# Eight modulation partials moved from ret_out and k_d to retention's values and gate, with the token sums in one run

## Chip, cores, metric

The kernel runs on one core of one Trainium2 chip. The metric is the time of the device for one execution in microseconds: 1294.65, the median of three runs (1294.34 to 1294.73).

## What is computed

One layer of a hybrid network over 128 context tokens and 512 latent tokens, 640 in all, with a model width of 1024. Cut to what matters here:

```python
shift1, scale1, gate1, shift2, scale2, gate2 = jnp.split(silu(cvec) @ w_ada + b_ada, 6, axis=-1)
h = rmsnorm(x, norm1_g) * (1.0 + scale1) + shift1
q_r, k_r, v_r, g_r, q_d, k_d, v_d, gates = split_projection(h @ w_in)
branch_r = (silu(g_r) * head_group_norm(retention(q_r, k_r, v_r))) @ w_ret_out
branch_d = rmsnorm(diff_attention(q_d, k_d, v_d)) @ w_diff_out
x = x + gate1 * ((gate_r * branch_r + gate_d * branch_d) @ w_o)
h2 = rmsnorm(x, norm2_g) * (1.0 + scale2) + shift2
x = x + gate2 * ((silu(h2 @ w_ffn_gate) * (h2 @ w_ffn_up)) @ w_ffn_down)
```

The modulation (the first line) is made once for the context's and once for the latents' conditioning vector. Its last four parts, gate1 to gate2, are not wanted until attention begins.

## The kernel before

**Products.** Every large product is made in float32 precision from high and low parts: ScalarE copies a weight tile to a rounded high part (`act_split`, L421), VectorE subtracts to get the low part (`dve_split`, L426), and TensorE adds three products of the parts. The projections run as phases one after another in the order of `PHASES`: qk_r, v_r, g_r, gate_r, ret_out, q_d, gate_d, k_d, v_d, diff_out, w_o and then the feed-forward net. A phase has units (i, par); a unit is one weight tile of 1 MB, of which two are buffered. There are three kinds of phase. `pe_T_unit` (qk_r, gate_r, ret_out, k_d, diff_out) makes results with channels on the partitions (L462). `pe_wide` (v_r, g_r, v_d and others) makes them with tokens on the partitions (L499); its group i of 512 columns takes the two units (i, 0) and (i, 1), which add up in the same banks. `pe_seven` (q_d, gate_d and the feed-forward's up units) makes a two by two block product from seven products of sums of blocks (L736). For the seven, GpSimd sums weight blocks (`weight_sums`, L1031 to L1045), ScalarE and VectorE split them (L758, L768), and VectorE adds the seven results up (`seven_sums`, L2253 to L2265).

**Modulation partials.** The last four parts are not made as one matrix product but in 16 partials of 256 columns (i, par of four phases). For one partial GpSimd's queue loads two halves of 512 KB (`load_ada`, L973; a half's load waits until VectorE is done with that half of the partial before), VectorE multiplies and adds them up over the eight blocks of rows, for two conditioning vectors (`ada_partial`: two plain products, L1927, and 14 multiply-adds, L1930), and TensorE sums over the partitions with a column of ones (`sums_over_partitions`, L448), behind the last product of the unit that the partial belongs to and ahead of that unit's signal. ScalarE copies the sums out (L1574), in ret_out VectorE (L2199). `ADA_FIRST` names the four phases that carry partials: gate_r, ret_out, k_d, v_d. The last partial of ret_out (`LATE_SUMS`) is carried over into q_d's first two units. `ada_home` says which of two sets of buffers a partial uses.

**Token sums.** For the seven products of q_d and gate_d the sums of token blocks are needed too. GpSimd makes them in ten additions of 128 x 1280 (`add_token_terms`, L1065), each waiting for the one before: two behind the loads of gate_r's partials, and two behind the loads of each ret_out partial. They are not wanted before q_d.

**Order of work.** Every engine runs its own list in order, and semaphores tie the lists. On VectorE, gate_r's last two units have the split for the unit ahead and then a partial. In retention's values and gate (v_r, g_r) VectorE only splits weights; at their start it still rotates the last keys (L2103 to L2108), and GpSimd then weighs the first queries and places the first states (L1001, L1005). `weight_sums` has one wait ahead of the third sum (L1038) for the first unit of q_d and of gate_d: until TensorE has finished all units before. The sum's buffer is the upper end of a weight buffer that only the phase before q_d uses.

Of the kernel before, what the change touches and what calls it, by code (L numbers as in the profile page):

```python
# [36 lines left out]
KT = D // P  # L37
# [70 lines left out]
ADA_FIRST = {"gate_r": 0, "ret_out": 4, "k_d": 8, "v_d": 12}  # L108
TURN_AFTER = {1: 0, 2: 1, 4: 2, 6: 3}
LATE_SUMS = ("ret_out", 1, 1)  # L110
# [69 lines left out]
def build(nc, a, o):  # L180

    with ExitStack() as ctx:
# [226 lines left out]
        ada_last = sem("ada_last")  # L409
# [28 lines left out]
        def ada_home(name, i, par):  # L438

            at_keys = name == "k_d" or (name == "v_d" and isinstance(i, int) and (i, par) == (0, 0))  # L440
            return (ada_b_k, ada_acc_k) if at_keys else (ada_b, ada_acc)
# [24 lines left out]
        def pe_T_unit(pe, name, i, par, hi, lo, split=None):  # L466

            for j in range(2):
                for k in range(KT):
                    if split and par == 0 and j == 0:  # L470
                        pe.wait_ge(split[0], split[1] + k + 1)
                    last = T_products(pe, par, j, k, hi, lo)
                if name in ADA_FIRST and j == 1 and (name, i, par) != LATE_SUMS:
                    last = pe_ada_sums(pe, name, i, par)
                last.then_inc(mm_done, 1)
# [5 lines left out]
        def pe_wide(pe, name, hi, lo, kt=KT, split=None, between=None):  # L481
# [3 lines left out]
            def wait_free(i, t):  # L485

                if i == 0 and t in (0, LAT_TILES - 1):
                    e, val = BEFORE[name][t // (LAT_TILES - 1)]
                    pe.wait_ge(freed[e], val)
                if i == 1 and t >= LAT_TILES - 1:  # L490
                    pe.wait_ge(freed[r], START[name][r] + t + 1)
                if i == 1 and name in ADA_FIRST and t == 0:
                    pe.wait_ge(ada_copied, 2)
# [9 lines left out]
            for i in range(COUNT[name] // 2):  # L503
                for par in range(2):
# [31 lines left out]
                    if name in ADA_FIRST:  # L536
                        if i == 1 and par == 0:
                            pe.wait_ge(freed[r], START[name][r] + TILES)
                        pe.wait_ge(ada_step, i * 32 + (16 * (ADA_FIRST[name] + par) + 32))
                        last = sums_over_partitions(pe, par, bank(ada_wide_bank(i, par), 4), ada_home(name, i, par)[1])  # L540
# [168 lines left out]
        def pe_seven(pe, name, i, par):  # L709

            n, first = seven_index(name, i, par), is_first_of_sums(name, i, par)
            r, val = BEFORE[name][par]
            pe.wait_ge(freed[r], val)
            if i:
                pe.wait_ge(freed["dve"], freed_after(name, i, par, 1) - 4)
            banks = [bank(4 * par + b, HALF) for b in (0, 1, 2, 3, 0, 1, 0)]
            sums0 = 0 if name in GATED else 4
            for p in range(SEVEN):
                if p < SEVEN - 1:
                    pe.wait_ge(seven_l, (SEVEN - 1) * n + p + 1)  # L720
                else:
                    pe.wait_ge(w_lo_done, unit_of(name, i, par) + 1)
                if first and p == T1:
                    pe.wait_ge(x_sum_l, sums0 + 1)
                if first and p == B22:
                    pe.wait_ge(x_sum_l, sums0 + 4)
                if p == T2:
                    pe.wait_ge(seven_copy, n + 1)
                if p == T4:
                    pe.wait_ge(seven_read, 5 * n + 1)  # L730
                if p == T3:
                    pe.wait_ge(seven_read, 5 * n + 2)
                x_hi, x_lo = of_tokens(name, p, True), of_tokens(name, p, False)
                for k in range(KH):
                    for m, (w, x) in enumerate(((seven_lo, x_hi), (seven_hi, x_lo), (seven_hi, x_hi))):
                        last = pe.matmul(banks[p], w[:, p, k, :], x[:, k, :], start=(k == 0 and m == 0),  # L736
                                         stop=(k == KH - 1 and m == 2))
                if p < SEVEN - 1:
                    last.then_inc(seven_mm, 1)
                else:  # L740
                    last.then_inc(mm_done, 2)
                if (name, i, par, p) == ("q_d", 0, 1, B22):
                    pe_ada_sums(pe, *LATE_SUMS).then_inc(ada_last, 1)

# [206 lines left out]
        def _(pool):  # L951
# [33 lines left out]

            with pool.Fori(0, 2) as i:
# [23 lines left out]
            place_ends()  # L1010
            with pool.Fori(0, RH - 1) as h:
# [9 lines left out]
            def weight_sums(name, i, par):  # L1021
# [14 lines left out]
                if (i, par) == (0, 0):  # L1036
# [33 lines left out]
            add_token_terms(0, 2)  # L1070
            for i in range(2):
                for par in range(2):
                    load_ada("ret_out", i, par)
                    add_token_terms(2 + 4 * i + 2 * par, 4 + 4 * i + 2 * par)

            for n, unit in enumerate(gated_units):
                if n == 2:
                    pool.wait_ge(ada_step, 16 * 9)
# [4 lines left out]
            load_ada("k_d", 0, 0)  # L1083
            following = [("k_d", 0, 1), ("k_d", 1, 0), ("k_d", 1, 1), ("v_d", 0, 0)]
            for n, (i, par) in enumerate(((0, 0), (0, 1), (1, 0), (1, 1))):
                load_ada(*following[n])
# [44 lines left out]
        def _(pe):  # L1131
# [122 lines left out]
            pe.wait_ge(rope_done, 4 + AHEAD)  # L1254
            keys_and_scores(0)
# [21 lines left out]
            def scores(n):  # L1277
# [8 lines left out]
                if n == 2:  # L1286
                    pe.wait_ge(ada_copied, 4)
# [106 lines left out]
        def _(act):  # L1394
# [159 lines left out]
            def dense_wide(name, evacuate, peel=False, following=None, groups=None):  # L1554

                groups = groups or COUNT[name] // 2
                for i in range(groups):
# [3 lines left out]
                    if name in ADA_FIRST:  # L1561
                        act.wait_ge(mm_done, 2 * unit_of(name, i, 0) + 2 + AHEAD)
                        copy_ada(name, i, 0, bank(ada_wide_bank(i, 0), 4)).then_inc(ada_copied, 1)
# [114 lines left out]
            def swap_queries(n):  # L1678
# [4 lines left out]
                if n == 1:  # L1683
                    act.wait_ge(ada_last, 1)
# [227 lines left out]
        def _(dve):  # L1912
# [171 lines left out]
            def dense_wide(name, evacuate, following=None):  # L2084

                groups = COUNT[name] // 2
                for i in range(groups):
                    for par in range(2):
# [4 lines left out]
                        if name == "v_d" and not (i == groups - 1 and par == 1):  # L2093
                            ada_partial(name, i + par, 1 - par)
                    evacuate(i)
# [24 lines left out]
            rotate_first(1, 1)  # L2120
            dense_wide("v_r", nothing)
# [74 lines left out]
            def copy_sums(i, par):  # L2196

                m = GATE1 + 4 * i + 2 * (ADA_FIRST["ret_out"] + par)
                dve.tensor_copy(mod[:, m:m + 2, :], bank(4 * par + 3, 4, HALF).rearrange("p (m s) -> p m s", s=2))  # L2199

            def gated_ret(i, par):

                for j in range(2):
                    dve.wait_ge(mm_done, ready("ret_out", i, par, j))
                    if j == 1 and ("ret_out", i, par) != LATE_SUMS:
                        copy_sums(i, par)
# [5 lines left out]
            ada_partial("ret_out", 0, 0)  # L2212
            gated_ret(0, 0)
            dve_split(dve, unit_of("ret_out", 0, 1) + 1, 0)
            ada_partial("ret_out", 0, 1)
# [3 lines left out]
            ada_partial("ret_out", 1, 0)  # L2219
# [48 lines left out]
            def gated_unit(n):  # L2268
# [6 lines left out]
                def after_first():  # L2275
# [4 lines left out]
                    elif n == 0:  # L2280
                        ada_partial(*LATE_SUMS, range(KT // 2))

# [11 lines left out]
                elif n == 0:  # L2294
                    ada_partial(*LATE_SUMS, range(KT // 2, KT))
                elif n == 1:
                    dve.wait_ge(ada_last, 1)
                    copy_sums(*LATE_SUMS[1:])
# [4 lines left out]
            ada_partial("k_d", 0, 0)  # L2303
# [3 lines left out]
            def during_rotation(i, par):  # L2307

                def work():
# [4 lines left out]
                    ada_partial("k_d", i + par, 1 - par)  # L2314
# [6 lines left out]
            def late_modulation():  # L2321

                dve.wait_ge(ada_copied, 4)
# [336 lines left out]
```

## Time and profile before

| | |
|---|---|
| median of three runs | 1294.65 us (1294.34 to 1294.73) |
| the profiled execution's own time | 1294.25 us |
| its span, first to last instruction | 1292.5 us |
| TensorE busy | 1249.9 us, 97% of the span |
| VectorE busy | 872.8 us, 68% |
| ScalarE, GpSimd busy | 512.8 us, 40%; 376.8 us, 29% |
| mean granted clock of TensorE | 0.996 |
| loads of half a partial, 512 KB | 4.1 us from issue to landing (median) |

In the views PE is TensorE's products, PEld its weight loads, DVE VectorE, ACT ScalarE, POOL GpSimd, SP the queue that loads weights; L1930 is line 1930 of the kernel. The stages in the trace: qk_r to 107 us, v_r to 162, g_r to 216, retention to 262, gate_r to 327, ret_out to 386, q_d to 441, gate_d to 496, k_d to 556, v_d to 616, attention to 737, then the rest. An instruction's duration runs from its issue to its end, so a wait for something that is no semaphore stands inside it; a wait for a semaphore stands in brackets as the idle time ahead of it.

### The profile page before, as it was taken

The numbers are of one execution on the slowest core, as the hardware profiler recorded it, in microseconds if no ns is written. First come the engines' busy times: TensorE is split into PE (matmuls) and PEld (weight loads), VectorE is DVE, ScalarE is ACT, GpSimd is POOL, SyncE is SP. The second block draws the span as 40 slices with busy tenths as digits, with TensorE's granted clock in tenths as the row PEclk, the third lists the DMA queues.
The fourth block names the chain that finished last, engine by engine and source line by source line (L and its number), as shares of the span: only waits on it lengthen the run. The fifth ranks groups of instructions, "written<-read, shape, count | busy, mean of one in ns | idle before, by whom it ended". The sixth has DMA issues, their size and how long they took to land.

```text
span 1292.5 us, 19497 instructions
## 1 busy us (share of the span) xinstructions
PE 1249.9 (97%) x7638; PEld 1141.0 (88%) x7638; DVE 872.8 (68%) x1393; ACT 512.8 (40%) x873; POOL 376.8 (29%) x291
## 2 busy tenths in 40 slices
PE   5999999999999999999999999999999999999997
PEld 2698888899999999988788899889998999889986
DVE  4654121487878797885799844479973889558966
ACT  5442233364123443213777622254431344313434
POOL 1002000312565441220799400005510445005400
PEclk9999999999999999999999999999999999999999
DMA  9634222143423336642200134311333123322222
GB/s 310 211 98 130 74 65 82 37 152 105 147 92 94 111 92 194 175 159 90 82 2 1 50 98 179 95 37 33 98 98 98 40 91 99 98 65 65 91 90 81
DMA packets 88054, 129.64 MB, mean 100 GB/s; under 512 B 3545, under 2 KB 64466, under 8 KB 87714
## 3 DMA queue, kind: packets, MB, share of 16 engines
q1 hardware_dynamic: 77024, 95.69, 23.3%
q0 software_dynamic: 8336, 29.58, 7.3%
q10 hardware_dynamic: 2610, 3.20, 1.0%
q8 instruction: 58, 0.95, 0.3%
q14 instruction: 26, 0.21, 0.1%
HBM read 117.43 MB, written 4.73 MB: 95 GB/s over the span
## 4 chain that ended last, share of the span: by engine, by line
PE 77%; DVE 7%; POOL 7%; ACT 3%; DMA 2%; issue 2%; SPq 0%; ACTq 0%; DVEq 0%; POOLq 0%
PE psum L499 28%; PE psum L736 24%; PE psum L462 17%; POOL probs L1102 3%; POOL probs L1108 3%; PE psum L1143 1%; DVE w_lo L426 1%; DMA ada_a<-in_w_ada 1%; DVE ada_acc L1930 1%; PE psum L654 1%; DVE seven_lo L768 1%; PE psum L448 1%; DMA ada_b_k<-in_w_ada 1%; ACT y_nat L1646 1%; PE psum L1251 1%
## 5 line engine op out<-in xcount | busy, mean ns | idle before, releaser
L426 DVE TENSOR_TENSOR w_lo<-w_raw,w_hi 128x2048 fp32r<-128x2048 f32 x49 | 118.2, 2413 | 161.7 <-ACT w_hi L421 158.5
L421 ACT ACTIVATE w_hi<-w_raw 128x2048 fp32r<-128x2048 f32 x49 | 93.6, 1909 | 149.1 <-PE psum L499 107.5
L768 DVE TENSOR_TENSOR seven_lo<-w_raw,seven_hi 128x512 fp32r<-128x512 f32 x140 | 119.0, 881 | 27.4 <-ACT seven_hi L758 27.4
L758 ACT ACTIVATE seven_hi<-w_raw 128x512 fp32r<-128x512 f32 x140 | 86.5, 627 | 127.7 <-PE psum L736 86.5
L499 PE MATMUL psum<-w_hi,hid 128*128 128x512 f32 x440 | 135.6, 389 | 0.0
L736 PE MATMUL psum<-h_hi,seven_lo 128*128 128x320 f32 x416 | 129.7, 312 | 2.1 <-DVE silu_g L2253 1.1
L736 PE MATMUL psum<-h_lo,seven_hi 128*128 128x320 f32 x416 | 129.3, 311 | 0.0
L736 PE MATMUL psum<-h_hi,seven_hi 128*128 128x320 f32 x416 | 129.3, 311 | 0.0
L499 PEld LDWEIGHTS psum<-w_hi,hid 128*128 128x128 f32 x440 | 82.6, 188 | 17.2
L462 PE MATMUL psum<-h_hi,w_lo 128*128 128x320 f32 x416 | 96.4, 313 | 0.3 <-DVE w_lo L426 0.3
L462 PE MATMUL psum<-h_lo,w_hi 128*128 128x320 f32 x416 | 94.8, 309 | 0.0
L462 PE MATMUL psum<-h_hi,w_hi 128*128 128x320 f32 x416 | 94.7, 309 | 0.0
L499 PE MATMUL psum<-w_lo,h_hi 128*128 128x512 f32 x240 | 94.1, 392 | 0.4 <-ACT mod L1574 0.4
L499 PE MATMUL psum<-w_hi,h_hi 128*128 128x512 f32 x240 | 93.5, 389 | 0.0
L499 PE MATMUL psum<-w_hi,h_lo 128*128 128x512 f32 x240 | 93.4, 389 | 0.0
L499 PE MATMUL psum<-w_lo,hid 128*128 128x512 f32 x220 | 86.0, 391 | 0.9 <-DVE w_lo L426 0.9
L1031 POOL TENSOR_TENSOR t_up<-w_raw 128x512 f32<-128x512 f32 x20 | 31.4, 1571 | 189.5 <-DMA w_raw<-in_w_ffn_gate 83.8
L736 PEld LDWEIGHTS psum<-h_hi,seven_lo 128*128 128x128 f32 x416 | 79.1, 190 | 2.6 <-issue 2.5
L736 PEld LDWEIGHTS psum<-h_lo,seven_hi 128*128 128x128 f32 x416 | 79.0, 190 | 0.1
L736 PEld LDWEIGHTS psum<-h_hi,seven_hi 128*128 128x128 f32 x416 | 78.8, 189 | 0.0
L736 PE MATMUL psum<-s_lo,seven_hi 128*128 128x320 f32 x240 | 74.2, 309 | 0.0
L736 PE MATMUL psum<-s_hi,seven_lo 128*128 128x320 f32 x240 | 74.2, 309 | 0.0
(358 smaller groups left out, 3189.0 us busy)
## 6 DMA issues: line engine op xcount, KB each, us to landing
w_raw<-in_w_in SPq DMA_DIRECT2D x32, 1024.0 KB, 5.5
ada_b<-in_w_ada POOLq DMA_DIRECT2D x22, 512.0 KB, 4.1
w_raw<-in_w_ffn_gate SPq DMA_DIRECT2D x11, 1024.0 KB, 5.4
w_raw<-in_w_ffn_up SPq DMA_DIRECT2D x11, 1024.0 KB, 5.3
ada_a<-in_w_ada SPq DMA_DIRECT2D x8, 1024.0 KB, 13.7
w_raw<-in_w_ffn_down SPq DMA_DIRECT2D x8, 1024.0 KB, 5.1
ada_b_k<-in_w_ada POOLq DMA_DIRECT2D x10, 512.0 KB, 4.1
w_raw<-in_w_ret_out SPq DMA_DIRECT2D x4, 1024.0 KB, 5.2
```

The costliest lines, as they stand in the source:

```text
L421: act.activation(w_hi[s][:, :, :], w_raw[s][:, :, :], ACT.Copy).then_inc(w_hi_done, 1)
L426: dve.tensor_tensor(w_lo[s][:, :, :], w_raw[s][:, :, :], w_hi[s][:, :, :].bitcast(F32), ALU.subtract).then_inc(w_lo_done, 1)
L448: last = pe.matmul(out[:, 2 * m + c:2 * m + c + 1], acc[:, slot, c, m * P:(m + 1) * P], ones_col[:, :], start=True, stop=True)
L462: last = pe.matmul(bank(4 * par + 2 * j + h, HALF), w[:, k, cs], x[:, k, h * HALF:(h + 1) * HALF], start=(k == 0 and n == 0), stop=(k == K ...
L499: last = pe.matmul(bank(WIDE_BANKS[i][t]), x[:, k, ts], wide(w, kk), start=(k == 0 and n == 0), stop=(k == kt - 1 and n == 2))
L654: last = pe.matmul(bank(2 * j + h, HALF), w[:, k, cs], x[:, k, h * HALF:(h + 1) * HALF], start=(k == 0 and n == 0), stop=(k == KT - 1 and ...
L736: last = pe.matmul(banks[p], w[:, p, k, :], x[:, k, :], start=(k == 0 and m == 0), stop=(k == KH - 1 and m == 2))
L758: done = act.activation(seven_hi[:, p, :, :], of_weights(p, name, i, par), ACT.Copy)
L768: done = dve.tensor_tensor(seven_lo[:, p, :, :], of_weights(p, name, i, par), seven_hi[:, p, :, :].bitcast(F32), ALU.subtract)
L1031: pool.tensor_tensor(t1[:, :, :], b12, b11, ALU.subtract).then_inc(seven_T, 1)
L1102: pool.tensor_scalar(p1, p1, sm[:, n % 8, 6:7], None, ALU.mult).then_inc(at_w, 1)
L1108: pool.tensor_tensor(p0, p0, p1, ALU.add).then_inc(at_a, 1)
```

## The change

The partials of ret_out go to v_r, those of k_d to g_r; `ADA_FIRST` gives the columns anew, all 16 partials stay. The first partial of v_r is loaded ahead of the swaps for the rotation and made on VectorE between the rotation of the last keys and the first split of v_r; each later one is made one unit ahead of the unit that sums it. In group 1 of v_r and g_r TensorE sums both partials behind unit (1, 0), and starts the group only when ScalarE has copied the two sums of group 0. The second and third of v_r's, and all of g_r's loads stand on GpSimd's queue behind the placing of the first states. ret_out and k_d carry nothing any more, nor does q_d. GpSimd makes the ten token sums in one run behind the last load of gate_r. Its wait ahead of the third weight sum stays for q_d's first unit alone. The load of the second rotation table moves one unit ahead, v_d's first load moves ahead of k_d's swaps, and the counts that other waits use follow. The third low part that is named in the change's few words (`weights_low(following, (T1, B22, T2))` behind the fourth addition of `seven_sums`) has no line in the diff.

```diff
-ADA_FIRST = {"gate_r": 0, "ret_out": 4, "k_d": 8, "v_d": 12}
+ADA_FIRST = {"v_r": 0, "g_r": 4, "gate_r": 8, "v_d": 12}
+ADA_WIDE = ("v_r", "g_r", "v_d")
-LATE_SUMS = ("ret_out", 1, 1)
...
         def ada_home(name, i, par):
-            at_keys = name == "k_d" or (name == "v_d" and isinstance(i, int) and (i, par) == (0, 0))
+            at_keys = name in ("v_r", "g_r") or (name == "v_d" and isinstance(i, int) and (i, par) == (0, 0))
...
         def pe_wide(pe, name, hi, lo, kt=KT, split=None, between=None):
                 if i == 1 and name in ADA_FIRST and t == 0:
-                    pe.wait_ge(ada_copied, 2)
+                    pe.wait_ge(ada_copied, 4 * ADA_WIDE.index(name) + 2)
+                if i == 0 and name == "g_r" and t == 0:
+                    pe.wait_ge(ada_copied, 4)
...
                         if i == 1 and par == 0:
                             pe.wait_ge(freed[r], START[name][r] + TILES)
-                        pe.wait_ge(ada_step, i * 32 + (16 * (ADA_FIRST[name] + par) + 32))
-                        last = sums_over_partitions(pe, par, bank(ada_wide_bank(i, par), 4), ada_home(name, i, par)[1])
+                        for slot in range(par, 2 - par if i else par + 1):
+                            pe.wait_ge(ada_step, i * 32 + (16 * (ADA_FIRST[name] + slot) + 32))
+                            last = sums_over_partitions(pe, slot, bank(ada_wide_bank(i, slot), 4), ada_home(name, i, slot)[1])
...
         def pe_seven(pe, name, i, par):
-                if (name, i, par, p) == ("q_d", 0, 1, B22):
-                    pe_ada_sums(pe, *LATE_SUMS).then_inc(ada_last, 1)
...
         def _(pool):
+            pool.wait_ge(n2t["h"]["lo"], KT)
+            load_ada("v_r", 0, 0)
             with pool.Fori(0, 2) as i:
                 for par in range(2):
                     swap_halves("qk_r", qk_r, P // 2, 0, 0, i, par)
...
             place_ends()
+            for i, par in ((0, 1), (1, 0), (1, 1)):
+                load_ada("v_r", i, par)
+            with pool.Fori(0, 2) as i:
+                for par in range(2):
+                    load_ada("g_r", i, par)
...
-                if (i, par) == (0, 0):
+                if (i, par) == (0, 0) and name != "gate_d":
                     pool.wait_ge(mm_done, 2 * unit + AHEAD)
                 pool.tensor_tensor(t2_sum[:, :, :], b22, t1[:, :, :], ALU.subtract).then_inc(seven_T, 1)
...
             with pool.Fori(0, 2) as i:
                 for par in range(2):
                     load_ada("gate_r", i, par)
-            add_token_terms(0, 2)
-            for i in range(2):
-                for par in range(2):
-                    load_ada("ret_out", i, par)
-                    add_token_terms(2 + 4 * i + 2 * par, 4 + 4 * i + 2 * par)
+            add_token_terms(0, len(terms))
             for n, unit in enumerate(gated_units):
-                if n == 2:
-                    pool.wait_ge(ada_step, 16 * 9)
+                if n == 1:
+                    pool.wait_ge(ada_step, 16 * 13)
                     pool.dma_start(rope_d[:, :, :], a["const_rope_diff"].rearrange("a p t -> p a t")).then_inc(ld_rope, 16)
...
-            load_ada("k_d", 0, 0)
-            following = [("k_d", 0, 1), ("k_d", 1, 0), ("k_d", 1, 1), ("v_d", 0, 0)]
-            for n, (i, par) in enumerate(((0, 0), (0, 1), (1, 0), (1, 1))):
-                load_ada(*following[n])
+            load_ada("v_d", 0, 0)
+            for i, par in ((0, 0), (0, 1), (1, 0), (1, 1)):
                 swap_halves("k_d", qk_d, P // 4, 8, DH, i, par, swapped_d)
...
+            pe.wait_ge(ada_copied, 8)
             keys_and_scores(0)
...
         def dense_wide(name, evacuate, peel=False, following=None, groups=None):
                         act.wait_ge(mm_done, 2 * unit_of(name, i, 0) + 2 + AHEAD)
-                        copy_ada(name, i, 0, bank(ada_wide_bank(i, 0), 4)).then_inc(ada_copied, 1)
+                        for slot in range(i + 1):
+                            copy_ada(name, i, slot, bank(ada_wide_bank(i, slot), 4)).then_inc(ada_copied, 1)
...
         def swap_queries(n):
-                if n == 1:
-                    act.wait_ge(ada_last, 1)
...
         def dense_wide(name, evacuate, following=None):
-                        if name == "v_d" and not (i == groups - 1 and par == 1):
+                        if name in ADA_FIRST and not (i == groups - 1 and par == 1):
                             ada_partial(name, i + par, 1 - par)
+                        elif name == "v_r":
+                            ada_partial("g_r", 0, 0)
...
             rotate_first(1, 1)
+            ada_partial("v_r", 0, 0)
             dense_wide("v_r", nothing)
             dense_wide("g_r", nothing)
...
-            ada_partial("ret_out", 0, 0)
...
-            ada_partial("ret_out", 0, 1)
...
-            ada_partial("ret_out", 1, 0)
...
         def gated_unit(n):
-                    elif n == 0:
-                        ada_partial(*LATE_SUMS, range(KT // 2))
...
-                elif n == 0:
-                    ada_partial(*LATE_SUMS, range(KT // 2, KT))
-                elif n == 1:
-                    dve.wait_ge(ada_last, 1)
-                    copy_sums(*LATE_SUMS[1:])
...
-            ada_partial("k_d", 0, 0)
...
-                    ada_partial("k_d", i + par, 1 - par)
...
         def late_modulation():
-                dve.wait_ge(ada_copied, 4)
+                dve.wait_ge(ada_copied, 12)
```

## Rows read from the trace of the kernel before

**Rows 1.** Windows by stage: busy us of each engine, TensorE's granted clock, DMA share, GB/s
```profile
357.00:400.00 43.00, 40.06 (x275) 39.82 (x276) 35.24 (x49) 13.28 (x18) 27.48 (x14) 1.00 0.28 86
400.00:512.00 112.00, 108.60 (x718) 107.61 (x719) 92.78 (x132) 43.72 (x67) 40.30 (x29) 0.97 0.42 123
```

**Rows 2.** Waits of TensorE, 340 to 620: us in total, times, longest
```profile
PE psum L736 <- DVE partial_gated L2256: 4.8, 2, 2.9
PE psum L736 <- DVE gate_d L2253: 1.0, 1, 1.0
...
PE psum L499 <- ACT mod L1574: 0.4, 1, 0.4
...
PE psum L448 <- DVE ada_acc_k L1930: 0.3, 1, 0.3
```

**Rows 3.** Timeline of TensorE: start us, duration us, engine, line, tiles, count, [idle before
```profile
399.87 0.38 PE L736 MATMUL psum<-h_sum_hi,seven_lo 128*128 128x320 f32 x1 [2.94 <-DVE partial_gated L2256]
...
454.86 0.39 PE L736 MATMUL psum<-h_sum_hi,seven_lo 128*128 128x320 f32 x1 [1.84 <-DVE partial_gated L2256]
```

**Rows 4.** Windows of 1 us behind the first of these stalls (granted clock third from last)
```profile
401.00:402.00 1.00, 1.00 (x6) 1.00 (x6) 1.00 (x3) 0.00 (x0) 0.00 (x0) 0.60 0.06 16
402.00:403.00 1.00, 1.00 (x6) 1.00 (x5) 0.97 (x2) 0.59 (x1) 0.00 (x0) 0.50 0.00 0
404.00:405.00 1.00, 1.00 (x7) 1.00 (x6) 1.00 (x2) 0.00 (x0) 0.00 (x0) 0.69 0.00 0
```

**Rows 5.** Timeline of VectorE in the first q_d unit
```profile
395.31 1.65 DVE L1927 TENSOR_SCALAR ada_acc<-ada_b,silu_c 128x256 f32<-128x256 f32 x2
396.88 2.45 DVE L1930 SCALAR_TENSOR_TENSOR ada_acc<-ada_b,silu_c,ada_acc 128x256 f32<-128x256 f32 x6
```

**Rows 6.** Timeline of GpSimd at the first gate_d unit
```profile
441.39 1.30 POOL L1038 TENSOR_TENSOR t_sum<-w_raw,t_gated 128x512 f32<-128x512 f32 x1 [10.35 <-PE psum L736]
```

**Rows 7.** Chain of work that ended last: start us, us, what
```profile
107.31 108.85 PE psum L499 x480
...
326.50 0.79 PE psum L448 x8
```

**Rows 8.** Timeline of VectorE, split for the second v_r unit
```profile
115.45 2.29 DVE L426 TENSOR_TENSOR w_lo<-w_raw,w_hi 128x2048 fp32r<-128x2048 f32 x1
```

**Rows 9.** Timeline of VectorE, last units of gate_r
```profile
315.05 4.49 DVE L426 TENSOR_TENSOR w_lo<-w_raw,w_hi 128x2048 fp32r<-128x2048 f32 x1 [5.07 <-ACT w_hi L421]
319.46 0.61 DVE L1927 TENSOR_SCALAR ada_acc<-ada_b,silu_c 128x256 f32<-128x256 f32 x2
319.99 5.62 DVE L1930 SCALAR_TENSOR_TENSOR ada_acc<-ada_b,silu_c,ada_acc 128x256 f32<-128x256 f32 x14
```

**Rows 10.** Timeline of GpSimd, 116 to 121
```profile
117.06 3.06 POOL L1001 TENSOR_TENSOR q_fb<-qk_r,w_q 128x512 f32<-128x512 f32 x2
120.08 0.73 POOL L1005 COPY state<-s_ends 128x256 f32<-128x256 f32 x2
```

**Rows 11.** Timeline of GpSimd, first two token sums
```profile
311.39 2.96 POOL L1065 TENSOR_TENSOR h_sum<-h_hi 128x1280 f32<-128x1280 f32 x1
314.42 2.97 POOL L1065 TENSOR_TENSOR h_sum<-h_sum,h_lo 128x1280 f32<-128x1280 f32 x1
```

**Rows 12.** Line 2356 of VectorE in groups (ns min/median/max); timeline at 719.5
```profile
L2356 DVE SCALAR_TENSOR_TENSOR probs<-probs,sm x31: 350/351/1394, 625.8 to 719.5; 128x128 f32<-128x128 f32 x31
...
719.52 1.27 POOL L1108 TENSOR_TENSOR probs<-probs 128x512 f32<-128x512 f32 x1
719.54 1.39 DVE L2356 SCALAR_TENSOR_TENSOR probs<-probs,sm 128x128 f32<-128x128 f32 x1
```

**Rows 13.** Timeline of VectorE and GpSimd, 871 to 876
```profile
871.10 2.48 DVE L2548 TENSOR_TENSOR s_sum<-s_sum,hf 128x1280 f32<-128x1280 f32 x1
...
872.31 2.44 POOL L1033 TENSOR_TENSOR w_raw<-w_raw 128x512 f32<-128x512 f32 x1
...
873.50 2.59 DVE L2549 TENSOR_TENSOR hf<-hf 128x1280 f32<-128x1280 f32 x1
```

More of the change, by code:

```diff
@@ L408, in build @@
         swap_q_in = [sem(f"swap_q_in{b}") for b in range(2)]
-        ada_last = sem("ada_last")
         h_sum_step, q_scaled, gate_row2_in = sem("h_sum_step"), sem("q_scaled"), sem("gate_row2_in")
@@ L472, in pe_T_unit @@
                     last = T_products(pe, par, j, k, hi, lo)
-                if name in ADA_FIRST and j == 1 and (name, i, par) != LATE_SUMS:
+                if name in ADA_FIRST and j == 1:
                     last = pe_ada_sums(pe, name, i, par)
@@ L1286, in scores @@
                 if n == 2:
-                    pe.wait_ge(ada_copied, 4)
+                    pe.wait_ge(ada_copied, 12)
                 if n >= 4:
@@ L2194, in low_of_h_sum @@
                 dve.tensor_tensor(h_sum_lo[n][:, :, :], h_sum[n][:, :, :], h_sum_hi[n][:, :, :].bitcast(F32), ALU.subtract).then_inc(x_sum_l, 1)
-            def copy_sums(i, par):
-                m = GATE1 + 4 * i + 2 * (ADA_FIRST["ret_out"] + par)
-                dve.tensor_copy(mod[:, m:m + 2, :], bank(4 * par + 3, 4, HALF).rearrange("p (m s) -> p m s", s=2))
             def gated_ret(i, par):
@@ L2204, in gated_ret @@
                     dve.wait_ge(mm_done, ready("ret_out", i, par, j))
-                    if j == 1 and ("ret_out", i, par) != LATE_SUMS:
-                        copy_sums(i, par)
                     x = one_tile(mixT, i * 4 + (2 * par + j))
```

## The prediction, made before any run of the changed kernel

> **What bounds the kernel now.** I read the page's busy line first (TensorE is busy 97% of the span), then the windows by stage, then TensorE's waits, then the timelines of the engines around each of them. TensorE sets the time nearly everywhere, so what a step is worth is what it adds to or takes from TensorE's idle time. In the two windows that hold the change's targets it stands still for 2.9 us of 43 and 3.4 us of 112 [rows 1]; in the second the granted clock also falls below 1. The waits name the causes [rows 2]: two waits of 4.8 us together for VectorE's read of a partial result (2.94 us ahead of 399.87 and 1.84 ahead of 454.86 [rows 3]), one of 1.0 just ahead of the second, and 0.3 for the first k_d partial. The clock costs extra: behind the long stall the 1 us windows grant 0.60, 0.50, 0.50 and 0.69, that is the lower level of 1.2 GHz [rows 4] (403 to 404 reads as 402 to 403 does), so 0.4 + 0.5 + 0.5 + 0.3 = 1.7 us are lost. Behind the second group of stalls, from 455 to 460, the same pattern stands once more, again 1.7.
>
> **What the change takes away.** *The late partial of ret_out.* In the first q_d unit VectorE runs half of a modulation partial (1.65 + 2.45 us) just where TensorE wants its partial result read [rows 5]. With the partial gone that read can start at 395.3, ahead of the 397 at which TensorE needs it. Gain 2.94 + 1.7 = 4.6. *The wait at the gate.* GpSimd waits 10.35 us for q_d's last unit before the first gate_d sum [rows 6]. That sum feeds ScalarE and VectorE low parts, VectorE comes late by some 3 us, and TensorE stalls twice. Freed, the sum runs at about 431, and the gate units should look like the later ones, which have no stall with the same rotation work. Gain 1.0 + 1.84 + 1.7 = 4.5. Late next is VectorE's rotation of the first queries; I leave up to 0.5 for it in the range. *k_d.* Its four partials go: 0.3. The partials in ret_out and k_d otherwise lay beside products, so their VectorE time buys nothing more. Sum of gains: 9.4.
>
> **What moves at no cost.** The eight sums of TensorE (0.79 each [rows 7]) only change place. Their sixteen loads move on GpSimd's queue: one pair ahead of the swaps, where GpSimd waits for retention's keys anyway, the others behind the first state copies, where it only waits for the heads. Per value or gate unit TensorE has 13.6 us (108.85 / 8) of products [rows 7], VectorE then 6.2 + 2.3 us, and one load lands in 4.1 us by the page; so every partial but the first is in time, with 2 us and more to spare. ScalarE's copies take the place of VectorE's. The query swap's wait for the late sums goes with them. The rotation table moves one unit ahead, and v_d's first load ahead of k_d's swaps, both beside products. The waits of the keys and scores on the copies are long met. The third low part has no line in the diff: it stays where it was.
>
> **What it adds, first place: the first partial of v_r.** It stands between the last rotation of the keys and the low split for the second v_r unit. Now that split runs at 115.45 for 2.29 us [rows 8], and TensorE gets to the unit at 107.31 + 13.6 = 120.9 [rows 7]: 3 us to spare, against a partial of 0.61 + 5.62 = 6.2 [rows 9]. Besides, the rotation that frees VectorE also frees GpSimd, whose two query products and two copies (3.06 + 0.73) run at 117 to 121 [rows 10]. For what the two engines do to each other see below: I take 2.9 of those 3.8 as added, since 0.9 of them was waiting or beside a fixed part (bounds 0 and 3.8). Partial done at 115.45 + 6.15 + 2.9 = 124.5, split at 126.7, TensorE resumes 5.8 later than now, of which 0.8 is its moved sum: 5.0, and a clock fall of 1.7, as in [rows 4] (bounds 0 and 3.4). *Before the third unit of v_r and of g_r* TensorE now waits for ScalarE's copy; v_d shows 0.4 for that wait [rows 2]: 0.7 for two.
>
> **What it adds, second place: all ten token sums in one run.** Before, GpSimd did them in pairs, each pair behind the loads of a ret_out partial. Now they follow the last gate_r load without a gap, from 311.4 on, at 2.97 us each [rows 11]. VectorE at that time has the split for ret_out and then gate_r's last partial, which ends at 325.61; TensorE takes it at 326.50 [rows 7, 9]: 0.9 us to spare. That partial now meets eight sums of GpSimd instead of none. What such a meeting costs: the split at 315.05 took 4.49 instead of 2.29, to 2.15 behind the end of the sum that ran [rows 9, 11], so it had waited for that whole instruction. A multiply-add with two SBUF inputs, the form of the partial, took 1.39 instead of 0.35 beside a GpSimd addition that had begun 0.02 earlier; it ended 0.14 behind it [rows 12]. And when both queues are full they take turns: VectorE's sum at 873.50 was issued behind its own predecessor, found GpSimd's instruction of 872.31 already waiting, and had to let it pass (2.59 instead of 1.49) [rows 13]. So each of the sixteen instructions of the partial waits for a whole token sum for as long as there are any. Worked out: the split ends at 319.5; eight sums are left, 8 x 2.97 = 23.8; in the seven gaps between them seven instructions of the partial run, 0.28 each (twice 0.14, for twice the columns), 2.0; then nine more at 5.62 / 14 = 0.40, 3.6. The partial is done at 348.9, and TensorE, which needs it at the end of gate_r's last unit, stands still for 22.4 us. Bounds: 0, if VectorE's queued instructions keep GpSimd out, and 24, if GpSimd never lets go. I take the turns, the only behaviour that [rows 13] show. A clock fall follows, 1.7 (bounds 0 and 3.4).
>
> The Trainium skill ("SBUF — State Buffer", section "SBUF: two separate sides") says the read and write pair that VectorE and GpSimd share is locked for a whole instruction, and counts a VectorE instruction with two SBUF inputs among those that need it against a GpSimd one that reads SBUF. By that rule the multiply-adds wait, and the sum is mine; by the splits' rows alone, with the multiply-adds free, it would be the third rival's. The row at 719.54 agrees with the rule.
>
> **The sum.** -9.4 + 5.0 + 1.7 + 0.7 + 22.4 + 1.7 = +22.1 us. The profiled execution took 1294.25 us (its span 1292.5 and 1.75 around it), 0.4 under the median of the runs, 1294.65. Forecast 1294.65 + 22.1 = 1316.8; I say 1316, as GpSimd's start-up may lie beside VectorE's instruction and shorten each turn a little.
>
> **Rivals.** *VectorE keeps the interface* between its back-to-back multiply-adds, and GpSimd waits out the partial. Then the gate_r partial ends in time, the v_r one at 121.6, its split at 123.8: cost 2.9 - 0.8 = 2.1, half a clock fall 0.9, and 0.7, against 9.4 gained: 1289, faster. It decides as soon as GpSimd takes less than 0.9 us from that partial. For it: the gaps between the multiply-adds are short, and no row shows a long run of them beside GpSimd. Against it: [rows 13]. *Several instructions to a turn*, because GpSimd's request is slow: with four to a turn the partial ends near 340, and the time is 1307. *The multiply-adds don't take part*, only splits and the two plain products do: those wait to 322.4 and 325.4, the partial ends at 331, stall 4.6 and clock 1.7; with 2.1, 0.9 and 0.7 in v_r this all but cancels the gain: 1295. Against it: [rows 12]. *The change doesn't do what it says*: if the gate's wait goes but something else holds the first gate_d unit, 4.5 of the gain stay out, and the main case reads 1321.
>
> **Chances.** Turns 0.75 (its own range 1307 to 1323, from the bounds of the clock and of the first partial), several to a turn 0.07, multiply-adds free 0.06, VectorE keeps the interface 0.10, anything else 0.02. A measurement of this kernel tells some 0.2%, 2.6 us, from no change. Faster 0.11, same 0.05, slower 0.84. For 8 in 10 the range reaches from 1302, which takes in several to a turn, to 1322.
>
> **What would show it.** Right: TensorE idle for some 20 us ahead of the sum of gate_r's last partial, waiting for VectorE; gate_r's last partial strung out over 30 us with a multiply-add of about 3 us after each token sum; 3 to 5 us idle ahead of the second v_r unit; no stall in q_d and gate_d, the clock at 1 there. Wrong: the token sums stretched instead of the partial, or the sums starting so late that they miss it; then the time falls below 1294. A stall left at the first gate_d unit would show that GpSimd's wait was not its cause.

## The result, and the profile after

The changed kernel takes 1317.53 us (median of 4 runs, 1317.02 to 1318.88), the kernel before, run beside it, 1294.69 (1294.34 to 1295.52). The ratio is 1.0177, with a 95% interval from 1.0159 to 1.0195: slower by 22.8 us. The forecast was 1316, the range 1302 to 1322. The profiled execution has a span of 1316.1 us, against 1292.5 before, so 23.6 us are to be found in it.

TensorE's waits, largest first (us in total, times, longest). These lines answer to [rows 2], whose view was cut to 340 to 620 us; this one is of the whole span:

```profile
PE psum L447 <- DVE ada_acc L1931: 20.5, 1, 20.5
...
PE psum L447 <- DVE ada_acc_k L1931: 4.9, 1, 4.9
...
PE psum L500 <- ACT mod L1577: 1.1, 3, 0.4
...
PE psum L738 <- DVE partial_gated L2250: 0.4, 1, 0.4
```

Line 447 is TensorE's sum of a modulation partial. It waits twice for VectorE, once for each place in which the forecast had put a cost. The 4.8 us for `partial_gated` have come down to 0.4, and those for `gate_d` are gone: the stalls that the change was to remove. The first two waits are to be followed on the three engines. First VectorE at the end of gate_r, then GpSimd, then TensorE (timelines; they answer to [rows 9, 11] and to the last line of [rows 7]; the stage now begins 16.8 us later than there, so the split of 315.05 is the one of 331.86):

```profile
331.86 4.49 DVE L425 TENSOR_TENSOR w_lo<-w_raw,w_hi 128x2048 fp32r<-128x2048 f32 x1 [5.07 <-ACT w_hi L420]
336.27 6.10 DVE L1928 TENSOR_SCALAR ada_acc<-ada_b,silu_c 128x256 f32<-128x256 f32 x2
342.29 21.45 DVE L1931 SCALAR_TENSOR_TENSOR ada_acc<-ada_b,silu_c,ada_acc 128x256 f32<-128x256 f32 x14
```

```profile
339.25 2.97 POOL L1072 TENSOR_TENSOR h_sum<-h_sum,h_hi 128x1280 f32<-128x1280 f32 x1
342.30 2.91 POOL L1072 TENSOR_TENSOR h_sum<-h_sum,h_lo 128x1280 f32<-128x1280 f32 x1
345.28 2.94 POOL L1072 TENSOR_TENSOR h_sum<-h_hi,h_sum 128x1280 f32<-128x1280 f32 x1
348.30 2.94 POOL L1072 TENSOR_TENSOR h_sum<-h_sum,h_lo 128x1280 f32<-128x1280 f32 x1
351.32 2.94 POOL L1072 TENSOR_TENSOR h_sum<-h_hi 128x1280 f32<-128x1280 f32 x1
354.33 5.95 POOL L1072 TENSOR_TENSOR h_sum<-h_sum,h_lo 128x1280 f32<-128x1280 f32 x2
```

```profile
363.79 1.86 PE L447 MATMUL psum<-ones_col,ada_acc 128*128 128x1 f32 x8 [20.48 <-DVE ada_acc L1931]
```

The fourteen multiply-adds that took 5.62 us take 21.45. GpSimd's sums are as long as ever; they start 3.02 us apart. The chain of waits shows how the two lists interleave (start us, us, what): six instructions in 15.25 us, one wait of 2.88 for the last sum, then, with GpSimd silent, eight in 3.25:

```profile
342.37 15.25 DVE ada_acc L1931 x6
357.62 2.88 issue
360.50 3.25 DVE ada_acc L1931 x8
```

So one multiply-add passes for each token sum. The two plain products ahead of them fare the same, 6.10 us instead of 0.61. The first place, v_r's first partial, in the timelines of VectorE, GpSimd and TensorE (to be read against [rows 8, 10]):

```profile
113.83 1.23 DVE L2109 TENSOR_TENSOR swapped<-swapped,rope 128x1024 f32<-128x1024 f32 x1 [5.02 <-DMA swapped<-qk_r]
...
116.23 0.61 DVE L1928 TENSOR_SCALAR ada_acc_k<-ada_b_k,silu_c 128x256 f32<-128x256 f32 x2
116.76 8.56 DVE L1931 SCALAR_TENSOR_TENSOR ada_acc_k<-ada_b_k,silu_c,ada_acc_k 128x256 f32<-128x256 f32 x14
125.24 2.28 DVE L425 TENSOR_TENSOR w_lo<-w_raw,w_hi 128x2048 fp32r<-128x2048 f32 x1
```

```profile
117.84 2.55 POOL L1003 TENSOR_TENSOR q_fb<-qk_r,w_q 128x512 f32<-128x512 f32 x2
120.33 1.14 POOL L1007 COPY state<-s_ends 128x256 f32<-128x256 f32 x2
```

```profile
125.37 1.87 PE L447 MATMUL psum<-ones_col,ada_acc_k 128*128 128x1 f32 x8 [4.93 <-DVE ada_acc_k L1931]
...
127.57 0.80 PE L500 MATMUL psum<-w_lo,h_hi 128*128 128x512 f32 x1 [0.33 <-DVE w_lo L425]
```

GpSimd's two products start at 117.84, when VectorE's multiply-adds have run for 1.1 us, and until GpSimd is done at 121.5 the two share the time; then VectorE has the rest to itself. The multiply-adds take 8.56 us in all. The split behind them, at 115.45 before, runs at 125.24. TensorE gets to the unit with 4.93 us to wait, takes 1.87 for the sums, and then still waits 0.33 for that split.

Behind both stalls the clock is at its lower level, 1.2 GHz. Windows of 1 us (granted clock third from last), the first fence from v_r up to the last whole window at half clock there, the second from gate_r, where TensorE works again from 363.79:

```profile
123.00:124.00 1.00, 0.00 (x0) 0.00 (x0) 1.00 (x3) 0.00 (x0) 0.24 (x1) 0.57 0.23 25
...
132.00:133.00 1.00, 1.00 (x4) 0.80 (x3) 1.00 (x4) 0.00 (x0) 0.00 (x0) 0.50 1.01 334
```

```profile
364.00:365.00 1.00, 1.00 (x6) 1.00 (x6) 0.00 (x0) 0.00 (x0) 0.00 (x0) 0.50 0.00 0
...
368.00:369.00 1.00, 1.00 (x5) 1.00 (x5) 0.62 (x1) 0.35 (x1) 0.00 (x0) 0.55 0.00 0
```

In v_r it came down during the idle time and the products from 127.57 to about 133.4 ran at half speed, which loses 5.8 / 2 = 2.9 us. In gate_r it had fallen at 348.4, and TensorE then worked from 363.79 to about 368.9 at half speed: 5.1 / 2 = 2.6 us. In q_d and at the first gate_d unit it now stays at 1 (one window from the first q_d unit nearly to the end of gate_d, in which 0.4 us are idle; most of the same work lies in the two windows of [rows 1], with 2.9 and 3.4 us idle):

```profile
425.00:520.00 95.00, 94.61 (x644) 94.14 (x643) 85.63 (x105) 45.17 (x71) 44.80 (x30) 1.00 0.40 117
```

The books, in us: gate_r 20.5 idle and 2.6 of clock; v_r 4.9 + 0.3 idle, 1.1 because its sums ran at half clock (1.87 instead of 0.79), and 2.9 of clock, together 9.2; two waits for ScalarE's copy, 0.35 each, 0.7; a new 0.4 at 508.71, among gate_d's units; against them the 9.4 of the forecast's gains. Sum 24.0, measured 23.6; TensorE was also done with qk_r 0.5 us sooner in this execution than in that of before (106.82 against 107.31). The expectations below reckon with 2.4 and 2.8 for the two losses of clock.

### The profile page after: what moved, and what is told of

It reads as the page before. It is cut to its first block, busy times and chain, and to the rows that moved or that the text cites. A ratio compares the mean times of both kernels' runs of the same rounds, so it can differ in the third digit from the quotient of the medians.

```text
span 1316.1 us, 19523 instructions
## 1 busy us (share of the span) xinstructions
PE 1252.3 (95%) x7638; PEld 1143.1 (87%) x7638; DVE 892.7 (68%) x1389; ACT 513.3 (39%) x877; POOL 373.9 (28%) x291
## 4 chain that ended last, share of the span: by engine, by line
PE 78%; DVE 10%; POOL 6%; ACT 2%; issue 2%; DMA 1%; SPq 0%; ACTq 0%; DVEq 0%; POOLq 0%
PE psum L500 27%; PE psum L738 22%; PE psum L461 21%; POOL probs L1103 3%; POOL probs L1109 3%; DVE seven_lo L768 2%; DVE ada_acc L1931 1%; DVE w_lo L425 1%; PE psum L1144 1%; PE psum L447 1%; DMA ada_a<-in_w_ada 1%; PE psum L656 1%; DVE ada_acc_k L1931 1%; PE psum L1252 1%; PE psum L1237 1%
## 5 line engine op out<-in xcount | busy, mean ns | idle before, releaser
L425 DVE TENSOR_TENSOR w_lo<-w_raw,w_hi 128x2048 fp32r<-128x2048 f32 x49 | 114.4, 2335 | 127.1 <-ACT w_hi L420 124.4
L768 DVE TENSOR_TENSOR seven_lo<-w_raw,seven_hi 128x512 fp32r<-128x512 f32 x140 | 124.5, 920 | 20.8 <-ACT seven_hi L758 20.6
```

What stands on the lines that cost most here:

```text
L425: dve.tensor_tensor(w_lo[s][:, :, :], w_raw[s][:, :, :], w_hi[s][:, :, :].bitcast(F32), ALU.subtract).then_inc(w_lo_done, 1)
L768: done = dve.tensor_tensor(seven_lo[:, p, :, :], of_weights(p, name, i, par), seven_hi[:, p, :, :].bitcast(F32), ALU.subtract)
```

## The experiments

All times below are medians; each ratio is against the kernel before, run beside the kernel in question, whose median was between 1293.65 and 1295.86 us. Differences from the changed kernel compare ratios, or spans where that is said.

**1. Token sums behind the partial.**

```diff
                     load_ada("gate_r", i, par)
+            pool.wait_ge(ada_step, 16 * 13)
             add_token_terms(0, len(terms))
```

> The changed kernel with one edit: GpSimd waits for gate_r's last partial to be finished before the first of the ten token sums, so that none of them runs beside that partial. Theory (turns: every instruction of the partial waits for one whole token sum): the 20.5 us of idle ahead of the sum of gate_r's last partial go, and some 2.4 us that the low clock took behind it; 1317.5 - 22.9 = 1294.6 us. The partial then takes about 6 us and is done near 326. Rival 1 (the partial is late for another reason, such as its load): the idle time stays, 1317. Rival 2 (the sums only carry the cost along): they meet ret_out's splits and the interface's reads instead, TensorE idles there, and the time lies between 1300 and 1315.

Measured: 1294.74 us, ratio 1.0006 (0.9996 to 1.0016). VectorE's timeline of gate_r's last partial in this kernel:

```profile
334.09 0.61 DVE L1929 TENSOR_SCALAR ada_acc<-ada_b,silu_c 128x256 f32<-128x256 f32 x2
334.62 5.63 DVE L1932 SCALAR_TENSOR_TENSOR ada_acc<-ada_b,silu_c,ada_acc 128x256 f32<-128x256 f32 x14
```

The partial is back at 5.63 us, and TensorE does not wait for it. The sums now collide with ret_out's splits instead (one split takes 4.65 us, one sum 4.90), but no TensorE wait names them. Both rivals fall: the partial's load was in time, and the cost was not carried along.

**2. v_r's first partial within the last rotation.**

```diff
             rotate_first(1, 0)
-            rotate_first(1, 1)
-            ada_partial("v_r", 0, 0)
+            ada_partial("v_r", 0, 0, range(KT // 2))
+            rotate_first(1, 1, lambda: ada_partial("v_r", 0, 0, range(KT // 2, KT)))
```

> The changed kernel with one edit: the first half of v_r's first partial runs ahead of the last rotation of the keys, the second half within that rotation, while VectorE waits for the swapped halves to land. Theory (the partial stands between the rotation and the split that TensorE needs next, and GpSimd's query products stretch it): the 4.9 us of idle ahead of its sum go, 1.1 for its sums at half clock, and 2.8 of clock behind it; 1317.5 - 8.8 = 1308.7 us. Rival (the v_r stall comes from the swap that lands later than before, not from the partial's place): the stall shrinks only by the stretch, some 3 us, 1314.

Measured: 1309.05 us, ratio 1.0117 (1.0100 to 1.0134). The v_r stall is gone, and nothing waits in its place. VectorE's timeline there:

```profile
104.15 2.45 DVE L1931 SCALAR_TENSOR_TENSOR ada_acc_k<-ada_b_k,silu_c,ada_acc_k 128x256 f32<-128x256 f32 x6
...
109.17 3.25 DVE L1931 SCALAR_TENSOR_TENSOR ada_acc_k<-ada_b_k,silu_c,ada_acc_k 128x256 f32<-128x256 f32 x8
114.28 1.23 DVE L2109 TENSOR_TENSOR swapped<-swapped,rope 128x1024 f32<-128x1024 f32 x1 [1.85 <-DMA swapped<-qk_r]
```

The whole partial stands in time in which VectorE waited for ScalarE and for the swap, and 1.85 us of that wait are still left behind it. The swap lands as late as in the changed kernel, so the rival, that the swap makes the stall, falls.

**3. Both moves.** The two edits above together.

> Both edits together in the changed kernel: token sums behind gate_r's last partial, v_r's first partial in the waits of the last rotation. Theory: the two places are all that the change costs beside 0.7 us of waits for ScalarE's copies, and its gains of 9.4 remain; 1317.5 - 22.9 - 8.8 = 1285.8 us, faster than the kernel before by some 9. Rival (the gains are not as large as the vanished waits, as VectorE or the clock takes part of them elsewhere): 1290 to 1295.

Measured: 1285.94 us, ratio 0.9937 (0.9920 to 0.9953), the fastest version here. Worked out from its ratio it saves 8.2 us; 9.4 less 0.7 and 0.4 would be 8.3.

**4. One run of sums in the kernel before.** All ten sums directly behind the last gate_r load; no other part of the change.

```diff
-            add_token_terms(0, 2)
+            add_token_terms(0, len(terms))
             for i in range(2):
                 for par in range(2):
                     load_ada("ret_out", i, par)
-                    add_token_terms(2 + 4 * i + 2 * par, 4 + 4 * i + 2 * par)
```

> The kernel before with one edit: the ten token sums in one run directly behind the last gate_r load, ahead of ret_out's loads. Nothing else of the change. Theory: the run of sums alone makes the stall at gate_r's last partial, 20.5 us and 2.4 of clock; 1294.7 + 22.9 = 1317.6 us. Rival (it takes the moved partials as well, or the sums would run beside it harmlessly as in the kernel before): 1295 to 1297.

Measured: 1316.93 us, ratio 1.0176 (1.0159 to 1.0193). TensorE's timeline:

```profile
346.80 1.87 PE L448 MATMUL psum<-ones_col,ada_acc 128*128 128x1 f32 x8 [20.50 <-DVE ada_acc L1929]
```

The same stall to 0.02 us, with none of the moved partials. It shows too what had kept the sums apart before: GpSimd's queue had the first ret_out load ahead of the third sum, and that load waits for the buffer that gate_r's last partial reads. In the kernel before, that partial ends at 325.61 [rows 9], and GpSimd's timeline has the two halves of the load and only then the third sum:

```profile
322.74 0.77 POOL L973 DMA_DIRECT2D ada_b<-in_w_ada  x1 [5.35 <-DVE ada_acc L1930]
325.91 0.75 POOL L973 DMA_DIRECT2D ada_b<-in_w_ada  x1 [2.40 <-DVE ada_acc L1930]
326.68 2.97 POOL L1065 TENSOR_TENSOR h_sum<-h_sum,h_lo 128x1280 f32<-128x1280 f32 x1
```

The moved loads took this wait out of the queue.

**5. Four of the ten sums ahead.** The wait of experiment 1, but behind the fourth sum.

```diff
+            add_token_terms(0, 4)
+            pool.wait_ge(ada_step, 16 * 13)
-            add_token_terms(0, len(terms))
+            add_token_terms(4, len(terms))
```

> The changed kernel, but only four of the ten token sums run ahead of gate_r's last partial; the other six wait until it is finished. Theory (one instruction of the partial to a whole token sum): six instructions of the partial that waited 3.02 us each now take 0.40, 6 x 2.62 = 15.7 us less idle ahead of the sum of that partial; 4.8 of the 20.5 stay, and up to 1 us of the clock comes back: 1317.5 - 16.2 = 1301.3 us, between 1300.5 and 1302. Rival (the stall is a matter of one collision or of the order of the queues, not of how many sums are left): it goes wholly, 1295, or stays, above 1310.

Measured: 1302.38 us, ratio 1.0069 (1.0054 to 1.0085), a little above the range that was given. TensorE's timeline:

```profile
348.04 1.58 PE L447 MATMUL psum<-ones_col,ada_acc 128*128 128x1 f32 x8 [4.67 <-DVE ada_acc L1933]
```

The stall is 4.67 us where 4.8 were expected: the cost goes by the number of sums left, 2.6 us each. What I had wrong was the clock. It fell at 348.4 and came back at about 355.2 (windows of 1 us):

```profile
348.00:349.00 1.00, 0.96 (x6) 0.96 (x7) 0.00 (x0) 0.00 (x0) 0.94 (x1) 0.69 0.00 0
...
354.00:355.00 1.00, 1.00 (x6) 1.00 (x5) 1.00 (x1) 0.00 (x0) 0.95 (x1) 0.50 0.00 0
355.00:356.00 1.00, 1.00 (x8) 1.00 (x8) 1.00 (x1) 0.00 (x0) 1.00 (x1) 0.90 0.00 0
```

TensorE works through all of it, so 6.8 / 2 = 3.4 us are lost, 0.8 more than behind the stall of 20.5 us. 15.8 less 0.8 is 15.0, the difference of the spans (1316.1 and 1301.1).

**6. The late partial emptied in the kernel before.**

```diff
-                        ada_partial(*LATE_SUMS, range(KT // 2))
+                        late_half(0)
...
-                    ada_partial(*LATE_SUMS, range(KT // 2, KT))
+                    late_half(1)
...
+            def late_half(half):
+                u = ADA_FIRST["ret_out"] + 1
+                dve.wait_ge(ada_b_in[half], 32 + 16 * (u + 1))
+                dve.memset(ada_acc[:, 1, :, :], 0.0).then_inc(ada_step, 8)
```

> The kernel before with the sixteen instructions of ret_out's late partial in the first q_d unit replaced by two fills of the same accumulator, so that the last of ret_out's modulation sums is left out of the computation. All else stands, the wait at the gate too. Theory (that partial held VectorE's read of the partial result): the stall of 2.94 us in the first q_d unit goes with 1.7 of clock behind it, 4.6 us under the kernel before; the stalls at the first gate_d unit stay. Rival (the clock would not have come back, or VectorE's read waits for something else next): 3 us or less.

Measured: 1288.65 us, ratio 0.9962 (0.9948 to 0.9976), which is 4.9 us. TensorE's waits:

```profile
PE psum L736 <- DVE partial_gated L2256: 1.8, 1, 1.8
...
PE psum L736 <- DVE gate_d L2253: 1.0, 1, 1.0
```

Of the two waits for `partial_gated` in [rows 2] the one of 2.9 is gone, the one of 1.8 at the first gate_d unit stands. In the windows of 1 us from 395 to 405 the clock is at 1, so neither part of the rival holds.

**7. The wait at the gate dropped in the kernel before.**

```diff
-                if (i, par) == (0, 0):
+                if (i, par) == (0, 0) and name != "gate_d":
                     pool.wait_ge(mm_done, 2 * unit + AHEAD)
```

> The kernel before without GpSimd's wait for q_d's last unit ahead of the first gate_d sum; nothing else of the change. Theory (that wait delays the low parts and so VectorE): the stalls of 1.84 and 1.0 us at the first gate_d unit go with 1.7 us of clock, 4.5 us under the kernel before; the q_d stall of 2.94 stays. Rival (the first gate_d unit is held by VectorE's rotation of the queries, which runs there in any case): the stalls stay within 1 us, and the time is that of the kernel before.

Measured: 1290.27 us, ratio 0.9966 (0.9955 to 0.9977), which is 4.4 us. GpSimd's timeline at the first gate_d unit, against [rows 6]:

```profile
429.08 1.63 POOL L1033 TENSOR_TENSOR w_raw<-w_raw 128x512 f32<-128x512 f32 x1
430.67 1.30 POOL L1038 TENSOR_TENSOR t_sum<-w_raw,t_gated 128x512 f32<-128x512 f32 x1
```

The sum runs at 430.67 instead of 441.39, without a wait, and no stall of TensorE is left from 425 to 462 us. The rotation of the queries still runs there and holds nothing up. In the third gate_d unit it does hold something up: there TensorE waits 0.35 us at 476.74 for VectorE's read behind a rotation of 2.32 us. That wait is not in the kernel before.

**8. The wait at the gate put back, with both moves.** The reverse of edit 7, in the kernel of experiment 3.

> The changed kernel with both moves (token sums behind gate_r's last partial, v_r's first partial in the waits of the last rotation) and with GpSimd's wait at the gate put back. Theory: the stalls at the first gate_d unit return, 2.8 us and 1.7 of clock; 4.5 us above the kernel with both moves, 1290.4. Rival (the wait no longer matters once the late partial of ret_out is gone, as VectorE then has time in hand): 1286.

Measured: 1289.86 us, ratio 0.9968 (0.9958 to 0.9979); by the ratios 4.0 us above experiment 3. TensorE's timeline:

```profile
450.68 0.38 PE L738 MATMUL psum<-h_hi,seven_lo 128*128 128x320 f32 x1 [0.98 <-DVE gate_d L2248]
...
454.51 0.47 PE L738 MATMUL psum<-h_sum_hi,seven_lo 128*128 128x320 f32 x1 [1.84 <-DVE partial_gated L2251]
```

Both stalls return with their old lengths, although the late partial is gone: the two gains do not lean on each other. The 0.35 us of experiment 7 is not there.

**9. The query products behind v_r's first partial.**

```diff
             load_ends(0)
+            load_ada("v_r", 0, 1)
+            pool.wait_ge(ada_copied, 1)
             weigh_queries(0)
             pool.wait_ge(r_s0, 32)
             place_ends()
-            for i, par in ((0, 1), (1, 0), (1, 1)):
+            for i, par in ((1, 0), (1, 1)):
```

> The changed kernel with one edit: GpSimd's two query products and two copies of the end states, which ran beside v_r's first partial, wait for ScalarE's copy of that partial's sums, and only v_r's second load goes ahead of them. Theory (turns there too): the partial takes 6.2 us again instead of 9.1, and the idle ahead of its sum shrinks by 2.9, from 4.9 to about 2.0; the clock gives back between 0 and 1.5 us. 1317.5 - 2.9 - 0.7 = 1313.9 us, between 1313 and 1315. Rival (the partial is stretched by its loads or by TensorE's clock, not by GpSimd): it stays at 9 us and the time at 1317. A miss by the new order: the second partial's load comes late, and a new stall stands ahead of the third unit.

Measured: 1315.28 us, ratio 1.0154 (1.0133 to 1.0174). VectorE's and then TensorE's timeline:

```profile
117.14 5.62 DVE L1933 SCALAR_TENSOR_TENSOR ada_acc_k<-ada_b_k,silu_c,ada_acc_k 128x256 f32<-128x256 f32 x14
```

```profile
122.82 1.05 PE L447 MATMUL psum<-ones_col,ada_acc_k 128*128 128x1 f32 x8 [1.97 <-DVE ada_acc_k L1933]
125.02 0.80 PE L500 MATMUL psum<-w_lo,h_hi 128*128 128x512 f32 x1 [1.15 <-DVE w_lo L425]
```

The partial is back at 5.62 us and its idle time at 1.97, as expected of the turns. The time came out a little above the range given. Two reasons stand in the trace: TensorE must wait for the split behind the partial in any case (1.15 us now, of which 0.33 were there before, the rest lay under the slow sums), and the clock gave next to nothing back (it was at half from 124.0 to 130.7, the products from 125.02 on among that, so 5.7 / 2 = 2.8 us were lost, against 2.9 in the changed kernel). The miss that was named beforehand did not come: ahead of the third unit stands a wait of 0.35 us for ScalarE's copy, as in the changed kernel.

## Why the prediction came out as it did

*The gains*, 9.4 forecast. The late partial (4.6) measured 4.9, the wait at the gate (4.5) measured 4.4 alone and 4.0 with both moves, all within their intervals. At the first gate_d unit nothing took the place of the stall. The 0.3 for k_d stands in the profiled execution of before, and not in those of experiments 4, 6 and 7, which keep k_d's partials; it is not shown to be a gain.

*The turns at gate_r.* The mechanism held: one multiply-add to one token sum, shown by the chain, by the same stall in the kernel before, and by the stall that shrinks with the number of sums. The term was 22.4 and measured 20.5. The step that was off is the seven gaps, 0.28 each, 1.5 us of the 1.9: the sums start 3.02 us apart with a multiply-add in between and 3.03 apart without one [rows 11], so the multiply-add costs GpSimd no time. (The first multiply-add of the view runs from 342.29 to 345.48, the sum that it waits for ends at 345.21, and the next has started at 345.28.) The text had named this and taken only 0.8 us for it. The rest is the tail, 3.25 us for eight multiply-adds and not 3.6 for nine. The Trainium skill ("SBUF — State Buffer", section "SBUF: two separate sides") says that the pair is held for the whole of an instruction and the other engine is blocked that long; the rows above agree for VectorE, which gets one multiply-add in per 3.02 us. For GpSimd they agree beside a split (the sum of 4.90 us in experiment 1), but beside a multiply-add no such block shows: the sums of 2.91 to 2.97 us are no longer than alone.

*The first partial of v_r.* The stretch by GpSimd was forecast at 2.9 and measured 2.94 (8.56 against 5.62); from the end of the rotation to TensorE's next product the forecast has 11.25 us and the trace 11.26. But the term was 5.0, and the trace has 6.3. The failed step is the "3 us to spare": VectorE waited 1.3 us longer for the swap than in the profile that I had read (5.02 against 3.73). It does not take the change for that. Its loads play no part in experiments 4, 6 and 7, where VectorE waited 5.27, 4.82 and 5.11 us for that swap; of these executions the one of before, which I had read, was the quick one. VectorE's timeline there, in the kernel before and in experiment 4:

```profile
113.05 1.23 DVE L2106 TENSOR_TENSOR swapped<-swapped,rope 128x1024 f32<-128x1024 f32 x1 [3.73 <-DMA swapped<-qk_r]
114.39 1.23 DVE L2105 TENSOR_TENSOR swapped<-swapped,rope 128x1024 f32<-128x1024 f32 x1 [5.27 <-DMA swapped<-qk_r]
```

The spare time read from one execution was too large. Why the landing varies was not settled.

*The clock* was forecast at 1.7 behind each new stall, taken from [rows 4]; it measured 2.9 in v_r and 2.6 at gate_r, inside the bounds of 0 to 3.4, but both times above the value taken.

*ScalarE's copies* cost 0.7 as forecast. The 0.4 at 508.71 came new: it is the wait behind a rotation of the queries that experiment 7 has too and experiment 8 has not, so it comes with the dropped wait at the gate. The forecast had up to 0.5 in its range for that rotation, which it saw at the first gate_d unit, and nothing in the sum.

So the sum of 22.1 stands against 23.6 in the spans: gate_r 1.9 too much, clock 2.1 and v_r 1.3 too little, the new wait 0.4, in all +1.9. That the time came out so near is in part luck, as terms that were too large and too small cancelled. Three rivals fall in the chain's three lines: VectorE does not keep the interface, a turn has one instruction, and the multiply-adds take part. The fourth falls with the first gate_d unit, where no stall is left.

## What to carry to other kernels

A wait in a queue can be what keeps two engines apart. Before a load or a wait is moved out of a queue, ask what the work behind it will now run beside; here ten sums of 3 us, themselves off the critical path, cost 23 us only because a load ahead of them was gone. Where a list of short VectorE instructions with two SBUF inputs meets long GpSimd ones, price it by the number of long instructions left, and put one wait between the lists. Spare time of 3 us that hangs on a transfer should be read from several executions.

## What the runs showed of the hardware that was not expected

The clock's cost does not grow with the stall. Behind 20.5 us of idle time TensorE lost 2.6 us at the lower level, behind 4.7 us it lost 3.4, and behind 4.9 in v_r 2.9 in the products and 1.1 in the sums ahead of them: what counts is how much of the low stretch is left when work comes back (the clock fell at 348.4, 348.4 and 123.1 and came back at 368.9, 355.2 and 133.4). In experiment 9, stalls of 1.97 and 1.15 us cost the products as much clock (2.8) as one of 4.9. Why the low stretch is 3.4 us long in [rows 4] and 6.8 to 20.5 us in these runs was not settled.
